# States stage of an FNet and RWKV-7 encoder on 8 cores: key factor before the decay scan, norm products in two parts, last tile's substitution row in its old turn

## Chip, cores and metric

The kernel is one program for all 8 cores of one Trainium2 chip. The metric is the device time of the slowest core in microseconds (us). TensorE is called PE here (its weight loads PEld), VectorE DVE, ScalarE ACT, GpSimd POOL and SyncE SP, as the profile does.

## What is computed

Two layers over 1024 positions of width 1024. The first mixes with a Fourier transform, the second with an RWKV-7 scan in both directions over 16 heads of 64; a gated feed-forward with a width-3 convolution follows each. The part that matters is the scan and what goes into it:

```
w_log = -softplus(-(w0 + tanh(xw @ w1) @ w2)) - 0.5;  decay = exp(-exp(w_log))
a_gate = sigmoid(a0 + (xa @ a1) @ a2)
kk = k * k_k;  kk = kk / max(norm(kk over a head), L2_EPS)
k_dir = k * (1 + (a_gate - 1) * k_a);  b_dir = kk * a_gate
for each position:                     # state is 64 x 64 for a head
    sa = state @ (-kk)
    state = state * decay + sa (x) b_dir + v (x) k_dir
    y = state @ r
```

## The kernel before

Each core owns 128 positions. The `states` stage computes, for both directions, what reaches them from the 14 other chunks of 64 positions (`NPOS` = 14, `LEN` = 896 positions). The channels go in 8 tiles of 128, that is 2 heads each (`KT` = 8). In a chunk the recurrence is solved as a triangular system of 64 x 64 blocks. Their 16 x 16 diagonal blocks are inverted row by row on DVE (`substitute`, 15 rows, two instructions a row), and the rest by matmuls (`merge`: M, Y0, Y1, Y2, Y3, O). `link` then carries the state through the 14 chunks.

The tiles run in a software pipeline written out by hand. `each_tile` goes over i = -2 to 8 (called turns here). In turn i tile i + 2 is prepared (`early`), tile i + 1 gets its Gram products `within("L")` and its substitution (`mid`), tile i is merged into operators (`late`), and the links of tile i - 1 are spread over the turn (`linked`). Each engine has its own `body` with its own fixed order; nothing is reordered when it runs, and a wait holds up all that is behind it on that engine.

The preparation of a tile crosses all engines:

- ACT squares the keys (`squares`). PE multiplies 7 blocks of 128 positions by the two-column `head` into `pa`, a sum for each of the two heads (7 blocks, 14 matmul records). ACT takes the root (`norm`), DVE clamps and inverts it (`V_NORM`), ACT spreads it to a wide tile `inv` (`A_WIDE`), PE turns `inv` by 7 products with the identity into `pa`, and DVE multiplies with the keys (`V_KK`, the keys' factor).
- PE makes the decay's low-rank product in two halves into `pw` (`low_rank(t, 0, ...)`, 512 and 384 columns). ACT takes a sigmoid of each (`grown(t, 0)`, `grown(t, 1)`), and DVE scans over the result (`V_SCAN`).
- When `V_KK` has read `pa`, PE puts the second low-rank product there (`low_rank(t, 1, pa, ...)`). ACT's sigmoid of it goes to DVE (`V_KA`) and POOL.

Between them lie the DMA round trips of the diagonal blocks on SP's queue: `send_blocks` writes L to DRAM and reads it back with one block a partition (`sub`). After row 15, `return_blocks` writes the inverses out and reads them into `DI`, which the M merge needs. The receptance products of the core's own positions (`receptance`) go into PE's turn after the second low-rank product. In turns 6 and 7 the preparation of the core's own positions takes the place of a tile's: `own_scan`, `own_norm`, `own_key` on DVE, `own_gates` and `own_decays` on ACT, `own_low_rank` on PE.

PE's order in a full turn: A, B, R and L products with a link after each (links 0 to 5), norm products, link 6, first half of `pw`, link 7, M, second half of `pw`, link 8, turned product, link 9, Y0, link 10, Y1, link 11, `pa` product, receptance, link 12, Y2, link 13, Y3, O. A and B count one link each and R and L two each. DVE's order around the change:

```
some(early, prepare, t, V_NORM)
some(early, prepare, t, V_SCAN)
some(mid, substitute, i + 1, range(1, 8))
some(early, prepare, t, V_KK)
...
for g in range(2):
    some(late, add, "Y1", Y1, i, g)
```

Row 15 of tile i is not with its other rows, but in the next turn, between the two takes of R. Lines of the profile: 2145 root, 2152 `inv`, 2026 sigmoid of `pw`, 2034 and 2039 the links' carries, 2020 M and Y0 copies (ACT); 2276 scan, 2279 `V_KK`, 2243 and 2247 substitution, 2255 Y additions, 2265 operators, 2364 the last step of `own_key`, 2207 bias, 2212 `hid_w` (DVE); 2684 norm products, 2486 and 2487 low-rank products, 2716 turned product, 2541 M and Y merges, 2558 links, 2597 receptance (PE).

Of the kernel before, what the change touches and what calls it, by code (L numbers as in the profile page):

```python
# [22 lines left out]
ALU = mybir.AluOpType  # L23
# [3 lines left out]
P = 128  # L27
D = 1024
S = 1024
KT = D // P  # L30
# [1558 lines left out]
def states(nc, sems, old_sems, put_sems, io, scr, fetch, keys, first, k_o, hn_o, wide_h, v_o, hid_o, r_o, g_o, early_tile, pc_o,  # L1589
# [5 lines left out]
    NTB = LEN // P  # L1595
# [23 lines left out]
    with Buffers(nc, "st", sems) as b:  # L1619
# [133 lines left out]
        A_SQ, A_NORM, A_WIDE, A_SG0, A_SG, A_AG, A_EP, A_EM, A_N = 1, 2, 3, 4, 5, 6, 7, 8, 8  # L1753
        V_NORM, V_SCAN, V_KK, V_KA, V_A, V_B, V_K, V_N = 2, 3, 4, 5, 6, 9, 10, 10
        P_GATE, P_KD, P_N = 1, 2, 2
# [48 lines left out]
        with nc.Block() as block:  # L1804
# [82 lines left out]
            def _(pool):  # L1887
# [54 lines left out]
                pool.memset(first[:, :, :], 0.0).then_inc(s["zero"], 1)  # L1942
                pool.wait_ge(s["set_v"], 4)

# [56 lines left out]
            def _(act):  # L2001
# [106 lines left out]
                def body(i, early, mid, late, linked):  # L2108
# [32 lines left out]
                    if i == KT - 1:  # L2141
                        own_gates(3)
                    if early:
                        act.wait_ge(s["sq"], t + 1)
                        act.activation(norm[:, :, :], pa[:, 0, 0:2 * NTB].rearrange("p (k h) -> p k h", h=2),
                                       ACT.Sqrt).then_inc(s["act"], 1)
                    steps(6)
                    if early:
                        act.wait_ge(s["dve"], V_N * t + V_NORM)
# [11 lines left out]
                    if late:  # L2161
                        take_merged("M", M, i)
                    if early:
                        grown(t, 1)
                    steps(8)
                    if i == KT - 2:
# [33 lines left out]
            def _(dve):  # L2200
                for dst in (raw_bias, raw_rows):
                    dve.memset(dst[:, :], 0.0).then_inc(s["blank"], 1)
                dve.wait_ge(s["set_a"], 2)
                for p0 in (32, 96):

                    r = slice(p0, p0 + 32)
                    dve.tensor_tensor(bias[r, :], raw_bias[r, :], f32(bias[r, :]), ALU.subtract).then_inc(s["set_v"], 1)
                dve.wait_ge(s["vec"], 32)
                dve.tensor_scalar(vec[:, 7, :], vec[:, 1, :], -1.0, 1.0, ALU.mult, ALU.add).then_inc(s["set_v"], 1)

                dve.wait_ge(s["c"], 32)
                dve.tensor_tensor(hid_w, hid_w, chunks(ag[:, :]), ALU.mult).then_inc(s["set_v"], 1)
                dve.tensor_tensor(hid_a, hid_a, chunks(ag[:, :]), ALU.mult).then_inc(s["set_v"], 1)
                dve.wait_ge(s["set_v"], 4)
                dve.wait_ge(s["mem"], MEM_FIRST)
# [204 lines left out]
                def body(i, early, mid, late, linked):  # L2420
# [10 lines left out]
                    some(late, take, "R", i, 0)  # L2431
                    some(late, substitute, i, range(15, 16))
                    some(late, take, "R", i, 1)
# [6 lines left out]
                    some(i == KT - 1, own_key, 1)  # L2440
                    some(early, prepare, t, V_NORM)
                    some(early, prepare, t, V_SCAN)
                    some(mid, substitute, i + 1, range(1, 8))
                    some(early, prepare, t, V_KK)
                    some(i == -2, own_inputs)
# [13 lines left out]
                    some(late, operator, i, 2)  # L2459
                    some(late, operator, i, 3)  # L2460
                    if i == KT - 2:
                        own_scan(0)
                        own_norm()
                        own_key(0)
# [10 lines left out]
            def _(pe):  # L2475
# [166 lines left out]
                def gate(tiles):  # L2642
# [8 lines left out]
                    if tiles.stop == KT:  # L2651
                        mm.then_inc(s["gate"], 1)

                def body(i, early, mid, late, linked):
                    t = i + 2
# [23 lines left out]
                    if early:  # L2679

                        pe.wait_ge(s["act"], A_N * t + A_SQ)
                        after(pe, s["act"], A_N * (t - 1) + A_AG)
                        for k in range(NTB):
                            mm = pe.matmul(pa[:, 0, 2 * k:2 * k + 2], sq[:, k * P:(k + 1) * P], head[:, :], start=True, stop=True)
                        mm.then_inc(s["sq"], 1)
                    if i == KT - 2:
# [6 lines left out]
                    if early:  # L2693
                        after(pe, s["act"], A_N * (t - 1) + A_SG)
                        after(pe, s["r_out"], i - 1)
                        pe.wait_ge(s["set_v"], 4)
                        low_rank(t, 0, pw, w2, hid_w, "pw", True, (0,))
                    one_link()
                    if i == 0:
# [3 lines left out]
                    if early:  # L2703
                        low_rank(t, 0, pw, w2, hid_w, "pw", True, (1,))
                    one_link()
# [6 lines left out]
                    if early:  # L2712

                        pe.wait_ge(s["act"], A_N * t + A_WIDE)
                        for k in range(NTB):
                            mm = pe.matmul(pa[:, k // 4, (k % 4) * P:(k % 4 + 1) * P],
                                           inv[:, k * P:(k + 1) * P], idn[:, :], start=True, stop=True)
                        mm.then_inc(s["pn"], 1)
                    one_link()
# [949 lines left out]
```

## Time and profile before

| | us |
|---|---|
| median of 3 runs | 1860.04 (1854.27 to 1860.16) |
| the profiled execution | 1866.54 |
| its span, slowest core (core 5) | 1864.8 |
| spans of the other cores | 1847.5 to 1862.9 |
| PE busy in the span | 1630.9 (87%) |
| DVE busy | 1146.7 (61%) |
| ACT busy | 700.0 (38%) |
| mean granted clock, core 5 | 0.880 |

Times in the rows are us from the start of the span. A granted clock of 1.00 is PE's 2.4 GHz, 0.50 is 1.2 GHz. A row of a timeline can be a run of equal instructions; then its duration is that of the run. The states stage of core 5 lies at about 1137 to 1605 us. Its turns i = 1, 2 and 3 are at about 1253 to 1300, 1300 to 1343 and 1343 to 1388.

### The profile page before, as it was taken

Reading aid. Unit: us, or ns where it says so; the run is one execution under the profiler, and the core shown is the slowest. Engines: PE = TensorE matmul, PEld = TensorE weight load, DVE = VectorE, ACT = ScalarE, POOL = GpSimd, SP = SyncE. Lnnn points to the kernel's source line nnn. Section 1 sums busy time; section 2 is a strip of 40 time slices with the busy share of each in tenths; the row PEclk is TensorE's granted clock in tenths of the full one; section 3 lists DMA queues with packets and bytes.
Section 4 is the critical chain, followed back from the end, with each engine's and each line's share of the span. In section 5 each row is a group of like instructions: output and inputs, shape, how many; then the busy total and the mean of one; then the engine's idle time right before and its main releaser. Section 6 shows DMA issues by size and latency. Waiting matters only on the chain. (4 is left out here: it accounts for less than half of the span.)

```text
span 1864.8 us, 31222 instructions; the slowest of 8 cores (1847.5 to 1864.8 us)
## 1 busy us (share of the span) xinstructions
PE 1630.9 (87%) x12733; PEld 1346.1 (72%) x12733; DVE 1146.7 (61%) x1782; ACT 700.0 (38%) x1215; POOL 538.0 (29%) x474
## 2 busy tenths in 40 slices
PE   4988999999999999998799893799989986666898
PEld 3787788878787878786578672577777775566897
DVE  7356765666666666667898912675555566665454
ACT  5223432322233233324456512434555553121243
POOL 0143455555555565541000144211112120400000
PEclk9697889999999999999799996677888877577999
DMA  7042021212121212125324054111111121226694
GB/s 215 12 133 62 16 64 34 68 35 68 35 68 34 68 34 68 34 58 136 114 45 113 23 157 141 27 32 31 40 37 38 39 56 26 45 30 194 219 307 144
DMA packets 209952, 144.54 MB, mean 78 GB/s; under 512 B 106527, under 2 KB 189599, under 8 KB 209810
## 3 DMA queue, kind: packets, MB, share of 16 engines
q1 hardware_dynamic: 202482, 125.23, 24.6%
q0 software_dynamic: 5152, 17.18, 3.1%
q8 instruction: 101, 1.65, 0.4%
q10 hardware_dynamic: 2176, 0.13, 0.1%
q14 instruction: 41, 0.34, 0.1%
HBM read 123.05 MB, written 19.47 MB: 76 GB/s over the span
## 5 line engine op out<-in xcount | busy, mean ns | idle before, releaser
L927 POOL TENSOR_TENSOR f_w_lo<-l_ff_w,f_w_hi 128x384 fp32r<-128x384 f32 x120 | 121.6, 1025 | 308.1 <-ACT f_w_hi L804 308.1
L109 PE MATMUL f_up<-l_x_hi,f_w_hi 128*128 128x512 f32 x372 | 149.3, 401 | 0.0
L110 PE MATMUL f_up<-l_x_lo,f_w_hi 128*128 128x512 f32 x372 | 148.5, 399 | 0.0
L111 PE MATMUL f_up<-l_x_hi,f_w_lo 128*128 128x512 f32 x372 | 148.4, 399 | 0.0
L109 PE MATMUL f_dn<-f_a_hi,f_wo_hi 128*128 128x512 f32 x320 | 128.6, 402 | 13.0 <-DVE everywhere L1122 13.0
L110 PE MATMUL f_dn<-f_a_lo,f_wo_hi 128*128 128x512 f32 x320 | 126.5, 395 | 0.0
L111 PE MATMUL f_dn<-f_a_hi,f_wo_lo 128*128 128x512 f32 x320 | 126.4, 395 | 0.0
L1122 DVE TENSOR_TENSOR everywhere<-f_dn,everywhere 128x512 f32<-128x512 f32 x176 | 113.2, 681 | 12.7 <-PE f_dn L111 12.0
L819 ACT ACTIVATE f_t<-f_up,l_taps 128x1024 f32<-128x1024 f32 x42 | 50.7, 1206 | 175.8 <-DVE f_up L1195 165.1
L804 ACT CAST f_w_hi<-l_ff_w 128x384 fp32r<-128x384 f32 x120 | 59.4, 512 | 91.3 <-PE f_dn L111 49.0
L1448 POOL DMA_INDIRECT scr_vt<-mp_out,mp_place x16 | 16.7, 1046 | 241.3 <-ACT mp_out L1399 238.9
L109 PEld LDWEIGHTS f_dn<-f_a_hi,f_wo_hi 128*128 128x128 f32 x320 | 61.2, 191 | 33.4 <-DVE everywhere L1122 21.2
L2034 ACT ACTIVATE st_SV<-st_pc,st_onward 64x64 f32<-64x64 f32 x208 | 63.9, 307 | 55.3 <-PE st_pc L2558 52.4
L109 PEld LDWEIGHTS f_up<-l_x_hi,f_w_hi 128*128 128x128 f32 x372 | 72.5, 195 | 15.3 <-issue 0.3
L110 PEld LDWEIGHTS f_up<-l_x_lo,f_w_hi 128*128 128x128 f32 x372 | 72.4, 195 | 15.3 <-issue 0.3
L111 PEld LDWEIGHTS f_up<-l_x_hi,f_w_lo 128*128 128x128 f32 x372 | 72.4, 195 | 15.0
L1100 DVE SCALAR_TENSOR_TENSOR f_t<-f_up,l_taps,f_t 128x1023 f32<-128x1023 f32 x42 | 53.9, 1283 | 29.3 <-ACT f_t L819 29.3
L109 PE MATMUL f_dn<-f_turned_x,f_w_hi 128*128 128x512 f32 x180 | 70.9, 394 | 0.3 <-POOL f_w_lo L927 0.3
L110 PE MATMUL f_dn<-f_turned_x,f_w_hi 128*128 128x512 f32 x180 | 70.8, 393 | 0.0
L111 PE MATMUL f_dn<-f_turned_x,f_w_lo 128*128 128x512 f32 x180 | 70.8, 393 | 0.0
L111 PEld LDWEIGHTS f_dn<-f_a_hi,f_wo_lo 128*128 128x128 f32 x320 | 61.3, 192 | 12.9
L110 PEld LDWEIGHTS f_dn<-f_a_lo,f_wo_hi 128*128 128x128 f32 x320 | 61.3, 192 | 12.1
(629 smaller groups left out, 4326.5 us busy)
## 6 DMA issues: line engine op xcount, KB each, us to landing
l_ff_w<-ffn_in SPq DMA_DIRECT2D x44, 512.0 KB, 7.1
everywhere<-ffn_in SPq DMA_DIRECT2D x16, 1024.0 KB, 13.8
l_ff_wo<-ffn_out SPq DMA_DIRECT2D x11, 1024.0 KB, 14.4
f_wo<-ffn_out SPq DMA_DIRECT2D x20, 512.0 KB, 7.2
l_ff_w<-ffn_in SPq DMA_DIRECT2D x6, 1024.0 KB, 13.9
fn_x<-fnet_fold SPq DMA_DIRECT2D x8, 512.0 KB, 5.9
fn_xr<-x_feat SPq DMA_DIRECT2D x8, 512.0 KB, 4.4
scr_h<-everywhere SPq DMA_DIRECT2D x8, 512.0 KB, 3.8
```

The source lines that it names most:

```text
L109: pe.matmul(out, whi, xhi, start=first, stop=False)
L110: pe.matmul(out, whi, xlo, start=False, stop=False)
L111: return pe.matmul(out, wlo, xhi, start=False, stop=last)
L804: act.copy(w_hi[:, slot(j, op), :], raw[op]).then_inc(s_whi, 1)
L819: act.activation(t[i][:, :].rearrange("p (a b) -> p a b", a=2), src, ACT.Identity, bias=c[:, k, 3:4], scale=c[:, k, 1:2]).then_inc(s_tap, 1)
L927: pool.tensor_tensor(w_lo[:, at, :], raw[op], f32(w_hi[:, at, :]), ALU.subtract).then_inc(s_wlo, 1)
L1100: dve.scalar_tensor_tensor(t[i][:, 1:S], flat[:, 0:S - 1], c[:, k, 0:1], t[i][:, 1:S], ALU.mult, ALU.add).then_inc(s_conv, 1)
L1122: dve.tensor_tensor(h[:, n, cc], dn[:, g % 4, :], h[:, n, cc], ALU.add).then_inc(s_add, 1)
L1448: pool.indirect_dma_start(scr["vt"], at, out[:, m % RS, :], None).then_inc(s_put[m % RS], 16)
L2034: act.activation(SV[q][half[hh], n + 1, hh, :], pc[half[hh], :], ACT.Copy, scale=onward[half[hh], t, n:n + 1]).then_inc(s["carry"], 1)
```

## The change

On DVE `V_KK` moves ahead of the scan. On PE the turned product moves directly behind M, and the second half of `pw` goes to where the turned product was; the norm products are cut, three blocks in the old place and four behind the first half of `pw`. On ACT link 6's carry goes ahead of the root, and the second sigmoid behind link 8's carry. For the last tile alone, row 15 goes behind the operators of turn 6, the turn of its other rows. At the start of the stage DVE does the two products with `ag` ahead of the two bias subtractions, and PE and POOL wait for all five operations instead of the first four. `squared(blocks)` and `turned(t)` are the old loops as functions.

```diff
-        V_NORM, V_SCAN, V_KK, V_KA, V_A, V_B, V_K, V_N = 2, 3, 4, 5, 6, 9, 10, 10
+        V_NORM, V_KK, V_SCAN, V_KA, V_A, V_B, V_K, V_N = 2, 3, 4, 5, 6, 9, 10, 10
...
-                pool.wait_ge(s["set_v"], 4)
+                pool.wait_ge(s["set_v"], 5)
...
+                    steps(6)
                     if early:
                         act.wait_ge(s["sq"], t + 1)
                         act.activation(norm[:, :, :], pa[:, 0, 0:2 * NTB].rearrange("p (k h) -> p k h", h=2),
                                        ACT.Sqrt).then_inc(s["act"], 1)
-                    steps(6)
-                    if early:
                         act.wait_ge(s["dve"], V_N * t + V_NORM)
...
+                    steps(8)
                     if early:
                         grown(t, 1)
-                    steps(8)
...
-                dve.wait_ge(s["set_a"], 2)
-                for p0 in (32, 96):
-
-                    r = slice(p0, p0 + 32)
-                    dve.tensor_tensor(bias[r, :], raw_bias[r, :], f32(bias[r, :]), ALU.subtract).then_inc(s["set_v"], 1)
                 dve.wait_ge(s["vec"], 32)
                 dve.tensor_scalar(vec[:, 7, :], vec[:, 1, :], -1.0, 1.0, ALU.mult, ALU.add).then_inc(s["set_v"], 1)
-
                 dve.wait_ge(s["c"], 32)
                 dve.tensor_tensor(hid_w, hid_w, chunks(ag[:, :]), ALU.mult).then_inc(s["set_v"], 1)
                 dve.tensor_tensor(hid_a, hid_a, chunks(ag[:, :]), ALU.mult).then_inc(s["set_v"], 1)
-                dve.wait_ge(s["set_v"], 4)
+                dve.wait_ge(s["set_a"], 2)
+                for p0 in (32, 96):
+
+                    r = slice(p0, p0 + 32)
+                    dve.tensor_tensor(bias[r, :], raw_bias[r, :], f32(bias[r, :]), ALU.subtract).then_inc(s["set_v"], 1)
+                dve.wait_ge(s["set_v"], 5)
...
-                    some(late, substitute, i, range(15, 16))
+                    some(late and i < KT - 1, substitute, i, range(15, 16))
...
                     some(early, prepare, t, V_NORM)
+                    some(early, prepare, t, V_KK)
                     some(early, prepare, t, V_SCAN)
                     some(mid, substitute, i + 1, range(1, 8))
-                    some(early, prepare, t, V_KK)
...
                     some(late, operator, i, 3)
+                    some(i == KT - 2, substitute, i + 1, range(15, 16))
...
+                def squared(blocks):
+                    for k in blocks:
+                        mm = pe.matmul(pa[:, 0, 2 * k:2 * k + 2], sq[:, k * P:(k + 1) * P], head[:, :], start=True, stop=True)
+                    if blocks.stop == NTB:
+                        mm.then_inc(s["sq"], 1)
+
+                def turned(t):
+                    pe.wait_ge(s["act"], A_N * t + A_WIDE)
+                    for k in range(NTB):
+                        mm = pe.matmul(pa[:, k // 4, (k % 4) * P:(k % 4 + 1) * P],
+                                       inv[:, k * P:(k + 1) * P], idn[:, :], start=True, stop=True)
+                    mm.then_inc(s["pn"], 1)
...
-                        for k in range(NTB):
-                            mm = pe.matmul(pa[:, 0, 2 * k:2 * k + 2], sq[:, k * P:(k + 1) * P], head[:, :], start=True, stop=True)
-                        mm.then_inc(s["sq"], 1)
+                        squared(range(0, 3))
...
-                        pe.wait_ge(s["set_v"], 4)
+                        pe.wait_ge(s["set_v"], 5)
                         low_rank(t, 0, pw, w2, hid_w, "pw", True, (0,))
+                        squared(range(3, NTB))
                     one_link()
...
                     if early:
-                        low_rank(t, 0, pw, w2, hid_w, "pw", True, (1,))
+                        turned(t)
                     one_link()
...
                     if early:
-
-                        pe.wait_ge(s["act"], A_N * t + A_WIDE)
-                        for k in range(NTB):
-                            mm = pe.matmul(pa[:, k // 4, (k % 4) * P:(k % 4 + 1) * P],
-                                           inv[:, k * P:(k + 1) * P], idn[:, :], start=True, stop=True)
-                        mm.then_inc(s["pn"], 1)
+                        low_rank(t, 0, pw, w2, hid_w, "pw", True, (1,))
                     one_link()
```

## Rows read from the trace of the kernel before

**Rows 1.** First line of the profile page: the span of the slowest core.

```profile
span 1864.8 us, 31222 instructions; the slowest of 8 cores (1847.5 to 1864.8 us)
```

**Rows 2.** ACT's sigmoid line, who waited for it: engine, tile, line: us, times.

```profile
  DVE st_once L2276: 58.2, 8
```

**Rows 3.** DVE in turn 3: start us, us, engine line op out<-in xcount [idle before <-releaser].

```profile
1363.50 2.02 DVE L2276 TENSOR_TENSOR_SCAN st_once<-st_reset,st_once 128x896 f32<-128x896 f32 x1 [8.52 <-ACT st_once L2026]
...
1370.19 1.14 DVE L2279 SCALAR_TENSOR_TENSOR st_once<-everywhere,st_vec,st_pa 128x896 f32<-128x896 f32 x1
1371.37 1.16 DVE L2255 TENSOR_TENSOR st_BT<-st_pm,st_mid 128x512 f32<-128x512 f32 x2
```

**Rows 4.** PE in turn 3, timeline.

```profile
1355.84 0.48 PE L2558 MATMUL st_pc<-st_SV,st_ops 128*64 128x64 f32 x4
1358.53 3.14 PE L2541 MATMUL st_pm<-st_DI,st_LF 64*64 64x64 f32 x56 [2.21 <-DMA st_DI<-scr_solved]
1361.59 0.91 PE L2486 MATMUL st_pw<-everywhere,st_low 128*128 128x384 f32 x2
...
1363.07 1.83 PE L2716 MATMUL st_pa<-st_idn,st_once 128*128 128x128 f32 x14
...
1371.38 1.86 PE L2486 MATMUL st_pa<-everywhere,st_low 128*128 128x512 f32 x2 [2.14 <-DVE st_once L2279]
...
1377.70 1.85 PE L2541 MATMUL st_pm<-st_BT,st_mid 64*64 64x64 f32 x56
```

**Rows 5.** DVE around the last tile, timeline.

```profile
1521.86 0.56 DVE L2265 TENSOR_TENSOR st_ops<-st_pm,st_one 128x384 f32<-128x384 f32 x1 [0.73 <-PE st_pm L2546]
...
1539.61 0.39 DVE L2247 TENSOR_REDUCE st_tri<-st_prod 112x15 f32<-112x225 f32 x1
...
1546.55 1.24 DVE L2364 SCALAR_TENSOR_TENSOR st_once<-l_own,st_once 128x1040 f32<-128x1040 f32 x1
1556.76 1.26 DVE L2255 TENSOR_TENSOR st_BT<-st_pm,st_mid 128x512 f32<-128x512 f32 x2 [8.97 <-PE st_pm L2541]
```

**Rows 6.** PE around the last tile, timeline.

```profile
1535.43 0.48 PE L2558 MATMUL st_pc<-st_SV,st_ops 128*64 128x64 f32 x4 [0.83 <-ACT st_SV L2034]
1547.10 3.25 PE L2541 MATMUL st_pm<-st_DI,st_LF 64*64 64x64 f32 x56 [11.19 <-DMA st_DI<-scr_solved]
```

**Rows 7.** PE in turns 1 and 2, timeline.

```profile
1281.70 1.13 PE L2486 MATMUL st_pa<-everywhere,st_low 128*128 128x512 f32 x2 [2.16 <-DVE st_once L2279]
...
1289.44 1.96 PE L2541 MATMUL st_pm<-st_BT,st_mid 64*64 64x64 f32 x56
...
1328.31 1.13 PE L2486 MATMUL st_pa<-everywhere,st_low 128*128 128x512 f32 x2 [0.97 <-DVE st_once L2279]
...
1333.05 1.85 PE L2541 MATMUL st_pm<-st_BT,st_mid 64*64 64x64 f32 x56
```

**Rows 8.** Stretch of turn 1: busy us of each engine, granted clock, DMA share, GB/s.

```profile
1284.00:1286.00 2.00, 2.00 (x7) 0.72 (x7) 0.00 (x0) 0.33 (x1) 0.00 (x0) 0.50 0.00 0
```

**Rows 9.** ACT in turn 3 and at the last tile, timeline.

```profile
1354.31 0.18 ACT L2145 ACTIVATE st_norm<-st_pa 128x14 f32<-128x14 f32 x1
...
1358.44 0.31 ACT L2039 ACTIVATE st_snap<-st_pc,st_decay 128x64 f32<-128x64 f32 x1
1360.54 0.59 ACT L2020 COPY st_mid<-st_pm 128x512 f32<-128x512 f32 x1 [1.78 <-PE st_pm L2541]
...
1538.96 0.64 ACT L2034 ACTIVATE st_SV<-st_pc,st_onward 64x64 f32<-64x64 f32 x2
```

**Rows 10.** DVE at the start of the stage, timeline.

```profile
1148.04 2.47 DVE L2207 TENSOR_TENSOR st_bias<-st_abk,st_bias 32x1024 fp32r<-32x1024 f32 x2 [7.40 <-ACT st_rows L2135]
...
1150.62 1.08 DVE L2212 TENSOR_TENSOR everywhere<-everywhere,st_once 128x896 f32<-128x896 f32 x1
```

**Rows 11.** SP's DMA issues at the start of the stage, timeline.

```profile
1143.97 0.43 SPq L1859 DMA_DIRECT2D st_low<-w  x1
```

**Rows 12.** DMA issues of 1137 to 1160: KB each, us to landing.

```profile
st_low<-w SPq DMA_DIRECT2D x1, 512.0 KB, 5.7
```

## The prediction

> **What bounds the kernel now.** I read the page first, for the span [rows 1]. The profiled execution took 1866.5 us, 1.7 us more than its span, and lies 6.5 us above the median of the runs shown (1860.04). The sum below is made against 1866.5, and the difference is then taken from 1860.04. The change touches only the states stage, about 1137 to 1605 us of the span, which is a pipeline over eight tiles with turns of some 41 to 48 us. The chain that ended last lies in the output stage and shows nothing of it, so I went by who waits for whom. VectorE (DVE) waits 58.2 us in all, in front of the decay scan, for ScalarE's sigmoid: 7 us a turn [rows 2]. That is no gain by itself. DVE idles elsewhere too, so what counts is what stands behind the scan.
>
> One turn, taken here as the turn i = 3 (1343 to 1388 us), shows it. On DVE the order is norm, scan, rows 1 to 7 of the substitution, the keys' factor (V_KK), then the Y1 additions: the scan starts at 1363.50 and V_KK only at 1370.19 [rows 3]. On TensorE (PE) what V_KK reads, the turned factors, is complete at 1363.07 + 1.83 = 1364.9, and the low-rank product for `pa`, which may not overwrite the bank before V_KK has read it, starts at 1371.38 after 2.14 us without work [rows 4]. From there PE runs into receptance and Y2 at 1377.70 nearly without a gap, and DVE waits for Y2. So from the M merge to O, PE is the path, and its one hole is the wait for V_KK. The M merge itself waits 2.21 us for the DMA of the solved blocks [rows 4], which starts after row 15 on DVE, and row 15 comes after O. The turn is therefore a loop: M to O on PE, then row 15, then a DMA, then M.
>
> The last tile is apart. Its row 15 ends at 1539.61 + 0.39 = 1540.0, behind the owners' norm and key work that follow the last operator at 1521.86 [rows 5], and its M merge waits 11.19 us on PE for that DMA [rows 6].
>
> **V_KK ahead of the scan, turned factors ahead of the second half of `pw`.** In turn 3 M ends at 1358.53 + 3.14 = 1361.7. The turned product follows at once, 1.83 us, to 1363.4. V_KK (1.14 us) then runs to 1364.6, in time in which DVE idles today. The link and the second half of `pw` (0.91 us from 1361.59 and its bias product) follow, so the sigmoid starts near 1365.1 and the scan near 1365.7, 2.2 us later than today [rows 3, 4]. Rows 1 to 7 no longer have V_KK behind them, so the Y1 additions come at 1371.37 + 2.2 - 1.14 = 1372.4 at the latest, and earlier where the rows wait for their blocks anyway. They feed Y2, which after the change would start at 1377.70 - 2.14 = 1375.6 or somewhat before. The cover is about 3 us; without it, each us would be given back one for one. Y0 and Y1 keep their place: the two products only change sides, and PE's work is the same.
>
> The PE wait that goes is 2.16, 0.97, 2.14, 2.13 and 2.14 us in the turns 1 to 5. The first three have rows [rows 4, 7]; the turns 4 and 5 repeat turn 3. That is 9.5 us, all on the loop.
>
> **The clock behind the wait.** In turn 2, where PE idles 0.97 us, the low-rank product and the receptance take from 1328.31 to 1333.05, 4.74 us. In turn 1, after 2.16 us without work, the same goes from 1281.70 to 1289.44, 7.74 us, and the granted clock is 0.50 (1.2 GHz) at 1284 to 1286; turn 3 takes 6.32 us [rows 4, 7, 8]. The turns 4 and 5 repeat 1 and 3 closely. The excess over 4.74 is 3.0 + 1.6 and the same again, 9.2 us. If the hole causes the fall, all of it goes; if the small gaps elsewhere cause it, none does. The row nearest is turn 2, with a short wait and no fall, so I take two thirds, 6 us, and keep 0 and 9.2 as the ends. The Trainium skill's page "TensorE: Matmul & The Clock Gate" (section "HAM oscillation — how this bites in real kernels") says that waits between bursts let the clock fall, so that the next burst starts slow. By that rule the sum would take the full 9.2.
>
> **The norm products split in two.** Three of seven columns stay before link 6, and four go behind the first half of `pw`. The PE work ahead of link 7 is the same in both orders and ends at 1355.84 in turn 3 [rows 4], so the square root comes there and not at 1354.31, 1.5 us later. Behind it stand the norm, the wide copy, a table load, the first sigmoid and link 7's carry on ScalarE (ACT), which today end at 1358.44 + 0.31 = 1358.75. They would end near 1360.3, just before the M copy starts (1360.54) [rows 9]. The turned product needs the wide copy by 1361.7 and has it near 1358. I cost the split at nothing. The cover is the wait for M. If it is gone, the M copies come late, and they have 4 us until Y0 needs their bank. What ACT does earlier (link 6's carry ahead of the root) only fills time. The second sigmoid behind link 8's carry costs at most that carry, 0.64 us, ahead of a scan that has cover.
>
> **The lead-in.** DVE's first operations change places: the products with `ag` now stand ahead of the two bias subtractions, and PE and POOL wait for all of them. The subtractions start at 1148.04 today and the `hid_w` product follows at 1150.62. In the new order `hid_w` must wait for `w2`, issued at 1143.97 and landed 5.7 us later, at 1149.7 [rows 10 to 12]. Then come 1.1 + 1.1 + 2.5 us, so PE starts near 1154.3, not 1151.8: 2.5 us late. POOL's gate work comes much later and does not feel it. The remaining norm columns also stand behind this wait. Against that, turned ahead of `pw` should save 1 to 2 us in each of the turns -1 and 0, where PE today waits for a sigmoid. I take +1 us for the lead-in, with -3 and +4 as ends.
>
> **Row 15 of the last tile in its old turn.** It now follows the last operator (1521.86 + 0.56) [rows 5], so its block is ready near 1523.4 and not at 1540.0. Today M starts 7.1 us after that. The new DMA would land near 1530.5, before PE is there: link 7 stands at 1535.43 [rows 6]. SyncE has nothing else queued ahead of it. So M starts near 1535.9, 11.2 us earlier. What is late next: link 8 waits for link 7's carry on ACT, which ends at 1539.6 behind the owners' exponentials [rows 9], and DVE is busy until 1546.55 + 1.24 = 1547.8 with the owners' keys [rows 5]. PE brings the first half of Y1 near 1547.5. The Y1 additions at 1556.76 [rows 5] therefore move to about 1548.2, a gain of 8.5 us. Bounds are 6.5, if PE stays at half clock until then, and 9.1, DVE's end. Everything behind hangs on these additions.
>
> **Sum.** 9.5 + 6 + 1 + 8.5 = 25 us. 1866.5 - 25 = 1841.5 for an execution like the profiled one, and 1860 - 25 = 1835 for the median.
>
> **Rivals.**
> - The clock stays as it is. Low stretches appear in other places of the turn too, in the norm products and M (1.2 GHz there: M's 3.14 us against 1.85 for a Y merge of the same count [rows 4]), where no long wait precedes. They may merely move. Then the 6 us are lost: 19 us, 1841. A second rule of the same page of the Trainium skill ("A second HAM failure mode: psum-queue depth-cycling") speaks for this, short idles between groups being enough to make the clock swing.
> - The later scan becomes the bound. If DVE is over 3 us later than I have it, Y2 waits for the Y1 additions in place of V_KK, and only the last tile and scraps remain: 8.5 + 2, about 1850. Against it: DVE idles long before Y2 today.
> - The last tile's wait only changes its name: M starts early, but the chain is held by DVE's keys, a carry or the owners' gates. At worst the 8.5 us become 2, 1842.
> - Slower. The clock falls more often: one low stretch of the kind in turn 1 costs 3.0 us. The sure part without the clock is 19 us, so it decides from more than six extra stretches over seven turns. With two in each turn, 14 x 3.0 - 19 = 23 us slower, 1883. Against it: nothing in the change makes PE idle more.
>
> **How the numbers follow.** The forecast has 0.55, the unchanged clock 0.20, the late scan 0.09, the renamed wait 0.08, slower 0.03, and 0.05 is left for more gain than the bounds. A measurement of this kernel can tell about 0.3% (5.6 us) from no change. Faster takes 0.94, within 0.3% 0.03, slower 0.03. The four bounds all at one end would give 13 or 32 us. The forecast's own range, with not all of them there at once, is 1829 to 1843. With the rivals down to the smaller gains and a little beyond the upper bounds, 1826 to 1849.
>
> **What would show it.** V_KK directly after the turned product, PE's wait before the `pa` product gone, receptance near 2.0 us in all turns; the scan still preceded by a wait, but with Y2's start some 2 to 4 us earlier after M; M of the last tile starting about 11 us earlier, with no DMA wait. Wrong would be: Y2 waiting for DVE, M copies starting late behind the first sigmoid, or the same share of low clock with the wait gone.

## The result and the profile after

The changed kernel takes 1833.45 us (median of 10 runs), the kernel before 1860.1 us beside it on the same chip: ratio 0.9853, 95% interval 0.9823 to 0.9884, that is 21.6 to 32.9 us less, 27.3 in the middle. 1835 was predicted, in a range of 1826 to 1849. The two medians are over all ten runs, one of them disturbed on each side; the ratios and all that follows compare undisturbed runs alone. The profiled execution took 1822.9 us. Its page begins so, to be held against [rows 1]:

```profile
span 1821.1 us, 31222 instructions; the slowest of 8 cores (1805.7 to 1821.1 us)
```

The spans of the profiled pair lie 43.7 us apart, more than the medians, because the states stage also began 13.8 us earlier on core 5 (first operation at 1125.00, before 1138.79). That start lies before anything the change touches, and it scattered between 1112 and 1148 us from run to run and from core to core. So I measure the stage by itself, from DVE's first memset of `st_abk` to POOL's last gather into `l_first`. As the middle of the eight cores it falls from 464.9 to 433.2 us. The columns behind it split the stage at the starts of the M merges of turn 0 and turn 6. All are middles of the eight cores (the mean of the fourth and fifth value), in us; the expectations of e5, e7 and e8 were written with 246.6 and 85.0 for the kernel after, where the table has 246.4 and 84.8.

| kernel | ratio to before, 95% | stage | start to M of turn 0 | turns 0 to 6 | M of turn 6 to the end |
|---|---|---|---|---|---|
| before | 1 | 464.9 | 83.3 | 269.9 | 111.4 |
| after | 0.9853 (0.9823 to 0.9884) | 433.2 | 84.8 | 246.4 | 101.8 |
| e1 row 15 alone | 0.9930 (0.9905 to 0.9956) | 454.2 | 84.3 | 269.5 | 100.2 |
| e2 after, row 15 as before | 0.9902 (0.9874 to 0.9929) | 448.2 | 84.9 | 249.6 | 113.2 |
| e3 keys' factor alone | 0.9872 (0.9836 to 0.9908) | 446.5 | 85.3 | 249.2 | 110.2 |
| e4 after, old setup | 0.9819 (0.9796 to 0.9842) | 431.6 | 83.1 | 247.5 | 101.8 |
| e5 before, hole half filled | 0.9972 (0.9930 to 1.0013) | 453.1 | 83.0 | 260.4 | 110.2 |
| e6 after, hole put back | 0.9972 (0.9935 to 1.0010) | 457.5 | 84.8 | 270.6 | 101.1 |
| e7 after, products unsplit | 0.9870 (0.9814 to 0.9925) | 429.9 | 81.6 | 246.7 | 101.8 |
| e8 e7 and old setup | 0.9788 (0.9758 to 0.9817) | 430.0 | 80.9 | 246.9 | 101.8 |
| e9 two edits alone | 0.9873 (0.9814 to 0.9933) | 434.6 | 84.9 | 249.2 | 101.5 |
| e10 after again | 0.9851 (0.9800 to 0.9902) | 434.0 | 84.9 | 248.0 | 101.6 |
| e11 small fills | 0.9837 (0.9798 to 0.9876) | 431.3 | 82.8 | 247.0 | 101.7 |

What the turns lost shows in one view of each trace. From M of turn 0 to M of turn 6 on core 5, before and then after: window; its length; busy us and number of PE, its weight loads, DVE, ACT and POOL; granted clock, DMA share, GB/s.

```profile
1225.74:1495.01 269.27, 248.44 (x4171) 198.84 (x4171) 153.29 (x328) 140.40 (x312) 49.15 (x34) 0.84 0.19 38
```

```profile
1212.96:1462.65 249.69, 239.44 (x4171) 198.02 (x4172) 147.80 (x326) 140.05 (x311) 45.66 (x34) 0.87 0.21 41
```

PE idles 20.8 us before and 10.3 after, and the same 4171 matmuls take 9.0 us less, at a higher mean clock. In the middle of the eight cores PE's idle time falls from 21.1 to 10.9 us and its busy time at a granted clock of 0.50 from 82.8 to 55.9 us. At half clock a product takes up to twice as long (the first half of `pw` 2.08 us against 1.12), so the 26.9 us less of it are worth up to 13.4 us. With the 10.2 of idle time that makes 23.6, and 23.5 were measured: some 10 us of the turns were idle time and 13 were clock.

**The turn.** DVE in turn 3 of the kernel after (start us, us, engine, line, operation, tiles; idle before and what ended it):

```profile
1341.78 1.15 DVE L2277 SCALAR_TENSOR_TENSOR st_once<-everywhere,st_vec,st_pa 128x896 f32<-128x896 f32 x1 [5.96 <-PE st_pa L2662]
1343.78 2.02 DVE L2274 TENSOR_TENSOR_SCAN st_once<-st_reset,st_once 128x896 f32<-128x896 f32 x1 [0.85 <-ACT st_once L2026]
```

and PE in the same turn:

```profile
1330.51 2.08 PE L2485 MATMUL st_pw<-everywhere,st_low 128*128 128x512 f32 x2
...
1335.45 3.25 PE L2540 MATMUL st_pm<-st_DI,st_LF 64*64 64x64 f32 x56
1338.64 3.03 PE L2662 MATMUL st_pa<-st_idn,st_once 128*128 128x128 f32 x14
...
1347.43 1.12 PE L2485 MATMUL st_pa<-everywhere,st_low 128*128 128x512 f32 x2
...
1352.17 1.85 PE L2540 MATMUL st_pm<-st_BT,st_mid 64*64 64x64 f32 x56
```

Against [rows 3, 4]: the keys' factor comes 0.1 us behind the last turned product and takes 1.15 us of DVE's idle time. The scan is still behind a wait, now 0.85 us. The product into `pa` starts without one. From M to Y2 it is 1352.17 - 1335.45 = 16.7 us instead of 19.2. What was expected of this turn is there. What was not is that the M merge and what stands ahead of it run at the low clock: the first half of `pw` takes 2.08 us, where it takes 1.12 in turn 2, and M takes 3.25. So M, which waited 2.21 us for its DMA before [rows 4], waits for PE here.

DVE's waits on core 5 show where its idle time went, against [rows 2] (tile and line waiting, who ended it: us, times, longest):

```profile
DVE st_once L2277 <- PE st_pa L2662: 42.3, 8, 6.3
...
DVE st_once L2274 <- ACT st_once L2026: 7.1, 8, 1.3
```

The 58.2 us in front of the scan have become 42.3 in front of the keys' factor and 7.1 in front of the scan. In front of these two operations DVE idles only 8.8 us less than before, while the stage of this core is 31.1 us shorter. The sum of DVE's waits did not price the change. PE's hole and what followed it did.

**The last tile.** DVE, against [rows 5]:

```profile
1486.71 0.56 DVE L2263 TENSOR_TENSOR st_ops<-st_pm,st_one 128x384 f32<-128x384 f32 x1 [0.74 <-PE st_pm L2545]
...
1487.76 0.39 DVE L2245 TENSOR_REDUCE st_tri<-st_prod 112x15 f32<-112x225 f32 x1
...
1511.34 1.24 DVE L2362 SCALAR_TENSOR_TENSOR st_once<-l_own,st_once 128x1040 f32<-128x1040 f32 x1
1512.49 1.15 DVE L2253 TENSOR_TENSOR st_BT<-st_pm,st_mid 128x512 f32<-128x512 f32 x2
```

PE, against [rows 6]:

```profile
1500.41 3.25 PE L2540 MATMUL st_pm<-st_DI,st_LF 64*64 64x64 f32 x56
...
1504.84 3.69 PE L2596 MATMUL st_pw<-l_own,everywhere 128*64 128x130 f32 x32
```

Counted from the last operator, M comes at +13.7 us instead of +25.2, with no DMA wait. The Y1 additions come at +25.8 instead of +34.9, and nothing precedes them but DVE's own work: they start where the owners' keys end.

**The lead-in.** DVE's first product with `ag`, and PE, at the start of the stage, against [rows 10]:

```profile
1136.54 1.09 DVE L2205 TENSOR_TENSOR everywhere<-everywhere,st_once 128x896 f32<-128x896 f32 x1 [9.48 <-DMA st_low<-w]
```

```profile
1141.18 2.08 PE L2485 MATMUL st_pw<-everywhere,st_low 128*128 128x512 f32 x2 [11.81 <-DVE st_bias L2211]
...
1143.91 1.86 PE L2655 MATMUL st_pa<-st_head,st_once 128*128 128x2 f32 x8
```

The first half of `pw` starts 16.2 us into the stage, before 13.0. Four of the seven norm products of the first tile stand behind it, so ScalarE's root starts at 1145.81, 20.8 us into the stage, before 10.5 (core 5).

### The profile page after: what moved, and what is told of

Read it like the earlier page. It is cut to its first block and busy times, and to the rows that moved or that the text cites. A ratio compares the mean times of both kernels' runs of the same rounds, so it can differ in the third digit from the quotient of the medians.

```text
span 1821.1 us, 31222 instructions; the slowest of 8 cores (1805.7 to 1821.1 us)
## 1 busy us (share of the span) xinstructions
PE 1595.9 (88%) x12733; PEld 1324.4 (73%) x12733; DVE 1141.9 (63%) x1782; ACT 698.5 (38%) x1215; POOL 529.2 (29%) x474
## 5 line engine op out<-in xcount | busy, mean ns | idle before, releaser
L109 PE MATMUL f_dn<-f_a_hi,f_wo_hi 128*128 128x512 f32 x320 | 127.4, 398 | 13.4 <-DVE everywhere L1122 13.4
L1177 DVE TENSOR_TENSOR f_up<-f_up,f_t 128x512 f32<-128x512 f32 x20 | 14.0, 700 | 90.6 <-PE f_up L111 89.9
L870 ACT COPY f_t<-f_dn 128x512 f32<-128x512 f32 x20 | 11.7, 587 | 153.5 <-PE f_dn L111 149.5
## 6 DMA issues: line engine op xcount, KB each, us to landing
everywhere<-ffn_in SPq DMA_DIRECT2D x16, 1024.0 KB, 11.2
l_ff_w<-ffn_in SPq DMA_DIRECT2D x6, 1024.0 KB, 11.8
```

The source lines that it names most:

```text
L109: pe.matmul(out, whi, xhi, start=first, stop=False)
L870: act.copy(one, dn[:, 0, :]).then_inc(s_copy, 1)
L1177: dve.tensor_tensor(c11, c11, one, ALU.add).then_inc(s_sum, 1)
```

## The experiments

Each is a small edit of one of the two kernels. e1 to e4, e5 to e7 with e9, and e8 with e10 and e11 ran on one chip each, beside the kernel before.

**e1: row 15 alone.** The kernel before with this edit:

```
-   some(late, substitute, i, range(15, 16))
+   some(late and i < KT - 1, substitute, i, range(15, 16))
...
    some(late, operator, i, 3)
+   some(i == KT - 2, substitute, i + 1, range(15, 16))
```

> The kernel before, with row 15 of the last tile alone moved into turn 6. Theory (the last tile's part is a term of its own, held by DVE's end in the forecast): the Y1 additions of the last tile come 9.1 us after their old time counted from the last operator of turn 6 (34.9 us before, 25.8 after the whole change), and the whole kernel gains 8.5 to 9.1 us. Rival (the wait only changes its name, or needs the faster turns ahead of it): M starts earlier, but the gain is 2 us or less.

Measured: 11.2 us less behind the M of turn 6 and nothing in the turns (269.5), whole 0.993, some 13 us. The Y1 additions come 9.1 us earlier, as forecast, but the edit is worth 11 us, not 8.5 to 9.1.

**e2: all but row 15.** The kernel after with those two lines as before.

> The changed kernel, with row 15 of the last tile back behind the owners' work in turn 7. Theory (the parts add): it loses 9 us against the changed kernel, so it is 18 to 20 us under the kernel before; the M merge of the last tile waits 11 us for its DMA again. Rival (the loop's gain was partly paid by the last tile): the difference to the changed kernel is over 12 us or under 5.

Measured: the turns keep most of their gain (249.6), the end loses it (113.2). Between with and without row 15 the end differs by 11.4 us, not 9. The stages differ by 15.0 us, over the bound of the rival, but most of the rest, 3.2 us, lies in the turns 0 to 6, whose code is the same in both kernels; the ratios differ by 0.0049, 9 us. The whole, 0.9902, and that of e1 add to 0.9832, against 0.9853 (0.9823 to 0.9884) for both: within the intervals the two parts add.

**e3: only DVE's order.** The kernel before with the keys' factor ahead of the scan, old orders of PE, ACT and setup:

```
-   V_NORM, V_SCAN, V_KK, V_KA, ... = 2, 3, 4, 5, ...
+   V_NORM, V_KK, V_SCAN, V_KA, ... = 2, 3, 4, 5, ...
...
    some(early, prepare, t, V_NORM)
+   some(early, prepare, t, V_KK)
    some(early, prepare, t, V_SCAN)
    some(mid, substitute, i + 1, range(1, 8))
-   some(early, prepare, t, V_KK)
```

> The kernel before, with one part alone: on DVE the keys' factor goes ahead of the scan, PE and ACT keep their old orders (second half of pw before the turned product). Theory (the gain is the place of the keys' factor on DVE; PE's swap only lets the factor start 1.6 us earlier): the keys' factor ends near 1366.0 where PE reaches the pa product at 1369.2, so the wait goes here too, with the low clock behind it; 15 to 19 us under the kernel before in the turns, scan 1.2 us later than before. Rival (the swap on PE is needed): PE still waits 1 us or more for the keys' factor in turns 1 to 5, and the gain is under 8 us.

Measured: from M of turn 0 to M of turn 6 PE's wait ahead of the `pa` product is 0.00 us on every core (9.4 to 12.4 before), and the turns take 249.2 us, 20.7 less, more than the 15 to 19 expected, of the 23.5 that the whole change takes off. This one line carries the turns. PE's exchange of the turned product with the second half of `pw` is not needed for it. In the lead-in the line costs something: the first scan starts 23.3 us into the stage instead of 18.9 (middle of the cores), and M of turn 0 comes at 85.3 us.

**e4: the setup as before.** The kernel after with the two bias subtractions of the setup ahead of the products with `ag` again, and the waits of PE, POOL and DVE on four of the five operations, as before.

> The changed kernel, with the setup of the stage in its old order (bias subtractions ahead of the products with ag, waits for four operations). Theory (the products wait for w2 and stand ahead of the subtractions): the first half of pw starts some 13 us after the stage's first instruction and not 16.2, and the time falls by 2 to 3 us more. Rival (what is late next is the gather of the owners' rows, or DVE's owners' work): the first half of pw starts earlier, but the first M merge does not, and the time is the same as with the change.

Measured: the first half of `pw` starts 11.7 us into the stage and not 14.4 (middle of the cores), and the M of turn 0 comes at 83.1 us instead of 84.8. The new order of the setup costs nearly 2 us as the change stands.

**e5: work in the hole.** The kernel before, with one more product of 512 columns ahead of PE's wait, its result not used:

```
    if early and 1 <= i <= 5:
        pe.wait_ge(s["act"], A_N * t + A_SG)
        pe.matmul(pw[:, :], w2[:, t * P:(t + 1) * P], hid_w[:, 0:8, :], start=True, stop=True)
    if early:
        pe.wait_ge(s["dve"], V_N * t + V_KK)
```

> The kernel before, with one thing added: in turns 1 to 5 TensorE does one more product of 128 x 512 (some 1.1 us at the full clock; into a tile that nobody reads then, its result is not used) in the hole before it waits for the keys' factor; VectorE's order is the old one. The change's saving in the turns (M of turn 0 to M of turn 6: 269.9 before, 246.6 after) is larger than the waits that went (9.8 us). Theory, the hole calls the low clock: with the hole filled the receptance behind it takes 2.0 us in all turns, M of turn 0 to M of turn 6 falls by 3 to 9 us, the whole by 0.2 to 0.5%. Rival, the low clock comes by the turns' own work or by the fall of all engines' load: the receptance still takes 3 us and more in some turns, the time stays within 0.2%. Third, VectorE's lateness is what moves all: the time stays although the clock rises, since the additions behind the keys' factor set the end of each turn.

PE on core 5 in turn 2 of that kernel (L2730 is the added product):

```profile
1309.63 1.12 PE L2730 MATMUL st_pw<-everywhere,st_low 128*128 128x512 f32 x2
1311.84 1.13 PE L2486 MATMUL st_pa<-everywhere,st_low 128*128 128x512 f32 x2 [1.08 <-DVE st_once L2279]
...
1316.58 1.85 PE L2541 MATMUL st_pm<-st_BT,st_mid 64*64 64x64 f32 x56
```

Nothing was taken away, 5 x 1.1 us were added, and the turns are 9.5 us shorter (260.4). From the `pa` product to Y2, 4.74 us at the full clock [rows 7], the kernel before needs 6.3 to 8.8 us in 25 of its 40 turns (five on each of eight cores), 6.52 in the mean. These 25 come behind waits of 1.88 to 3.16 us, the other 15 behind waits of 0 to 1.51. The filled one waits 0 to 1.92 us, in half of the turns 1.07 to 1.13, and needs 4.6 to 4.8 in all 40. Length alone does not decide near the border: the wait of 1.92 us was harmless here, one of 1.88 us in the kernel before was not. (6.52 - 4.74) x 5 = 8.9 us of slow clock went with the hole. Over the six turns PE idles 3.4 us less than before and has 5.6 us more to do, and its busy time at half clock falls from 82.8 to 60.5 us, worth 11 us: that makes the 9.5, within 1 us. The whole time shows it faintly (-13 to +2 us), the stage clearly.

**e6: the hole put back.** The kernel after, where the `pa` product in turns 1 to 5 also waits for DVE's first Y1 addition:

```
+   if early and 1 <= i <= 5:
+       pe.wait_ge(s["md"], MD_N * i + m_taken["Y1", 0][1])
```

> The kernel after, with one wait added: in turns 1 to 5 TensorE's product into pa also waits for VectorE's first Y1 addition, so that a hole of 2 us or so stands again in each of them, while the keys' factor is made as early as in the kernel after. Theory, hole plus clock: M of turn 0 to M of turn 6 rises by the five holes (10 to 12 us) and by up to 9 us of low clock behind them, the receptance again takes over 3 us in some turns; the whole is 0.6 to 1.1% above the kernel after. Rival, holes alone: 10 to 12 us, receptance 2.0 us in all turns. Second rival, the gain came from VectorE being earlier with the scan and additions and not from TensorE's wait: the time stays within 0.2% of the kernel after.

PE on core 5 in turn 3, and a stretch behind the wait (busy us of PE, its weight loads, DVE, ACT, POOL; granted clock, DMA share, GB/s):

```profile
1341.23 2.01 PE L2485 MATMUL st_pa<-everywhere,st_low 128*128 128x512 f32 x2 [3.23 <-DVE st_BT L2253]
...
1349.12 1.85 PE L2540 MATMUL st_pm<-st_BT,st_mid 64*64 64x64 f32 x56
```

```profile
1343.00:1345.00 2.00, 2.00 (x4) 0.78 (x3) 0.00 (x0) 0.00 (x0) 0.00 (x0) 0.50 0.00 0
```

In five turns PE idles 11.8 us more (middle of the cores), and the turns are 24.2 us longer. From the `pa` product to Y2 39 of 40 turns need 6.3 us and more, all 40 have 6.77 in the mean: (6.77 - 4.74) x 5 = 10.2 us. 11.8 + 10.2 = 22 of the 24.2. A hole of 2.4 us costs about double its length here. The gain of the change in the turns is gone (270.6, before 269.9; whole 0.9972), although DVE makes the keys' factor as early as in the kernel after: the gain came through PE.

**e7: the products unsplit.** The kernel after with all seven norm products ahead of link 6:

```
-   squared(range(0, 3))
+   squared(range(0, NTB))
...
    low_rank(t, 0, pw, w2, hid_w, "pw", True, (0,))
-   squared(range(3, NTB))
```

> The kernel after, with all seven norm products back ahead of link 6 (the split undone, everything else as after). Theory of the prediction: the split is worth nothing either way, since the wide copy waits for VectorE's normalising and that for the root, which waits for the last of the seven products; moving four of them ahead of the first half of pw brings the root forward by at most the 1.2 us of the products ahead of it and M back by as much: within 2 us (0.1%) of the kernel after. Rival, the split shortens the links' wait: 3 to 6 us slower than the kernel after in M of turn 0 to M of turn 6. Rival, the split delays the root: 3 to 6 us faster.

Measured: in the turns nothing (246.7 and 246.4), as forecast there. But the M of turn 0 comes 3.2 us earlier, at 81.6 us. ScalarE's root of the first tile, on core 5:

```profile
1147.89 0.18 ACT L2146 ACTIVATE st_norm<-st_pa 128x14 f32<-128x14 f32 x1
```

That is 11.0 us into the stage (its start is at 1136.86), in after 20.8.

**e8: unsplit, and the setup as before.** e4 and e7 in one kernel.

> The kernel after with the seven norm products back ahead of link 6 and the setup in its old order. The kernel with the first of these alone had its first M 3.4 us earlier in the stage than the kernel after (81.6 against 85.0 us, middle of the cores), the one with the second alone 2.0 us (83.1). Theory A, both are one delay: four of the seven norm products stand behind the first half of pw, which waits for VectorE's setup, and only the setup's new order makes that wait long; the norm products taken out of there, the root no longer depends on it. Then the first M stays at 81 to 82 us and the whole comes out as with the unsplit products alone. Theory B, the two add: first M at 79.5 to 80, stage 427.5 us. Both: 0.984 or below to the kernel before, 0.1 to 0.4% under the kernel after on the same chip.

Measured: M of turn 0 at 80.9 us, stage 430.0, as e7 (429.9). That is nearer to Theory A (81 to 82) than to Theory B (79.5 to 80): split and setup order are mostly one delay. It does not settle it. The cores of one run lie up to 7 us apart there (78.2 to 85.3), so 0.7 us between e7 and e8 decides nothing, and with the old setup too the split costs 2.2 us (e4 against e8), so the new setup is not all that makes it dear. It has the lowest ratio of all, 0.9788 (0.9758 to 0.9817). Its ratio lies 0.0063 below that of e10 on the same chip, some 12 us and more than expected, with intervals that just touch. Of these 12 us the stage explains 4; the rest, if it is more than scatter, lies outside the stage and stays open.

**e9: the two edits alone.** e1 and e3 in one kernel: the old orders of PE, ACT and setup.

> The kernel before with two edits alone: the keys' factor ahead of the scan on VectorE and row 15 of the last tile back in its old turn. Old order of the setup, old orders on TensorE and ScalarE. Theory: these two edits make all of the gain (they gave 20.7 us in the turns and 11.2 us at the end when made alone), the others are worth nothing and the setup's new order costs about 2 us: ratio to the kernel before 0.981 to 0.984, at least as fast as the kernel after. Rival: the new orders of TensorE and ScalarE are worth 3 us that only show together with the end's saving: 0.984 to 0.988.

Measured: 0.9873, stage 434.6, with the turns at 249.2 and the end at 101.5. These two edits give 30.3 of the 31.7 us of the stage. The middle of the ratio lies where the rival had it, but its interval reaches over both expectations, so the ratio does not tell them apart. The stage says what the orders of PE and ACT are worth. In the turns PE idles 13.7 us here and 15.0 in e3, with the new orders 10.6 to 11.1 (after, e2, e4, e10), so they save some 3 us; the time at half clock scatters too much to add to it. In the lead-in they are worth 4 us, 84.9 here against 80.9 in e8, and in the kernel after the split and the new setup take these 4 us away again (84.8).

**e10: the kernel after again.**

> The kernel after, unchanged, on the chip of these runs. Ratio to the kernel before 0.985, stage near 433 us, first M near 85 us; it shows how far the ratios of the other runs of this call stand from the change itself.

Measured: 0.9851, stage 434.0, M of turn 0 at 84.9. The stage repeats within about 1 us and the turns within 1.6. Over kernels whose code for a piece is the same, M of turn 0 comes at 84.8 to 84.9 us (after, e2, e6, e10) or 83.0 to 84.3 (before, e1, e5), and the turns take 246.4 to 249.6 us (after, e2, e4, e10). This is the scale for small differences in the table.

**e11: small idles filled.** e7 with three products of 128 columns in turns 1 to 5, in the small waits ahead of the next groups, their result not used:

```
def fill():
    if early and 1 <= i <= 5:
        after(pe, s["act"], A_N * (t - 1) + A_SG)
        after(pe, s["r_out"], i - 1)
        pe.matmul(pw[:, 0:128], w2[:, 0:P], hid_w[:, 0:2, :], start=True, stop=True)
```

> The kernel after with the norm products unsplit and, in turns 1 to 5, three small products of 128 columns on TensorE (0.28 us each at the full clock; their result is not used), ahead of the second diagonal group and of both receptance groups, where TensorE now waits 0.17, 0.30 and 0.27 us for ScalarE. The turns of that kernel take either 38.5 to 40 or 41.5 to 43.5 us, the longer ones with a stretch of low clock from the groups for the next tile's blocks through the norm products and M. Theory, short idles call that stretch too: filled, the longer turns become rarer and M of turn 0 to M of turn 6 falls from 246.7 by 3 to 10 us. Rival, only waits of a microsecond and more matter, the low stretch comes from elsewhere: M of turn 0 to M of turn 6 stays or rises by up to 1 us, whole time within 0.2% of the unsplit kernel.

Measured: turns 247.0, nothing gained, as the rival said. Three fills are 0.84 us of work for 0.74 us of waits. Longer turns are now near 42.2 us and not 43.2, but more of them are long; the sum is the same. PE is busy at half clock for 49.5 us of the six turns, in e7 for 54.0, a difference no larger than that between after and e10 (55.9 and 61.6). What calls the low stretch that is left was not found.

## Why the prediction was right, and where it missed

**The wait ahead of `pa`, 9.5 us.** Right. From M of turn 0 to M of turn 6 it is 0.00 us on every core of after; it was 9.4 to 12.4 us there, 10.5 in the middle. The agreement of the sizes is in part luck: in the turns 1 to 5, which the 9.5 counts on core 5, the middle of the cores is 8.1, and turn 0, which it does not count, adds 2.6.

**The clock behind it, 6 us with 0 and 9.2 as ends.** The mechanism is shown by e5 and e6; this term of the sum was mis-sized. All 40 turns of after need 4.74 us from the `pa` product to Y2, which is 8.9 us, and over the whole of the turns the clock gave some 13 us. The reason given for two thirds, turn 2 with a wait of 0.97 us and no fall, was evidence for the full end and not against it. It shows that a short wait is harmless, and e5, which shortens them to 1.92 us at most, confirms just that. The Trainium skill's page "TensorE: Matmul & The Clock Gate" (section "HAM oscillation — how this bites in real kernels") lets the clock fall at waits between bursts. The trace agrees, also for waits shorter than those of the page's own case: 8.9 us here, 10.2 us when e6 puts the hole back. The rival by which the low stretches merely move is refuted: behind the wait they are gone, and PE's busy time at half clock fell by 26.9 us in all. Low stretches ahead of M remain, as in turn 3, and there the turn gained nothing: from the M of turn 2 to that of turn 3 it is 43.2 us on core 5, before 42.7. The six such intervals of that core gained -0.5 to 7.5 us each. "Receptance near 2.0 us in all turns" holds in the turns 1 to 5; in turn 7 the first of its two receptances took 3.69 us on core 5.

**The turns together.** 9.5 + 6 was forecast, 15.5 us. 23.5 came (21.9 in e10): 10.2 of PE's idle time and 13.4 of clock, 8.9 of it behind the `pa` product and 4.5 elsewhere in the turn, where the prediction had put nothing. Why the clock fell less often there too stays open; e3, without the new orders of PE and ACT, has it as well (busy at half clock 53.7 us, before 82.8).

**The cover of DVE.** Right in the turns: the scan starts 8.3 us after M in turn 3, before 5.0, so 3.4 us later and not the 2.2 forecast, and Y2 still waits for nothing. The rival of the late scan did not come. V_KK ran where DVE idled.

**The lead-in, +1 us.** This step failed. M of turn 0 came 1.5 us later, not 1 us earlier. The late start of PE was seen (2.5 us forecast, 3.2 measured), and the prediction even names the norm columns behind it. But it did not carry this on: "I cost the split at nothing" was worked out for turn 3 only, where the wait for M covers it. In turn -2 there is no M, and the four products behind `pw` hold the root, and with it the wide copy, the turned product and the keys' factor. e7 gives that its price, 3.2 us. With the products unsplit the lead-in gains 1.7 us, near the +1 forecast. Two more sizes were off there. The keys' factor ahead of the scan was costed only where the scan has cover; in the lead-in it holds the first scan back by 4.4 us, and M of turn 0 comes at 84.9 and 85.3 us in e9 and e3, against 83.0 to 84.3 in the three kernels with the old lead-in. The new orders of PE and ACT gave 4 us (e9 against e8), the upper end of the 1 to 2 us in each of two turns.

**The last tile, 8.5 us with 9.1 as the upper end.** Right in the mechanism: M earlier with no DMA wait (by 11.5 us, 11.2 forecast), and DVE's keys the next to hold the Y1 additions, which come 8.1 to 9.3 us earlier on the eight cores, 9.1 in the middle. The size missed: 11.2 us in e1, 11.4 between e2 and after. Missing from the prediction is what PE does while DVE is busy: the receptance of the last tile stands between Y1 and Y2. Before, it ran behind Y1, beside the additions, and Y2 came after it. Now PE mostly has it done when the additions come, as on core 0 of after:

```profile
1506.35 1.15 DVE L2253 TENSOR_TENSOR st_BT<-st_pm,st_mid 128x512 f32<-128x512 f32 x2
1508.37 1.26 DVE L2253 TENSOR_TENSOR st_mid<-st_pm,st_mid 128x512 f32<-128x512 f32 x2 [0.87 <-PE st_pm L2540]
```

From the first additions to the next it is 2.0 us on seven of eight cores, before 3.9 on all; core 5, where another receptance, ahead of Y0, took 3.69 us at half clock and made all behind it later, has 3.3. In e1 it is 2.0 on three cores only and 3.2 to 3.9 on the other five; some of its 11.2 us lies ahead of the last operator of turn 6, where the cores differ by up to 5 us. The prediction followed the chain to one operation and said that everything behind hangs on it. What hung on PE got shorter too.

**The whole.** 25 us was forecast and 27.3 measured, but the stage fell by 31.7. By its pieces PE's idle time was too small by 0.7, the clock by 7.4 and the end by 1.1 (9.6 in the whole change, since that piece is 1.8 us longer in e2 than before). Against these stands the lead-in, too good by 2.5. 25 + 9.2 - 2.5 = 31.7 us. The whole time, with its interval of 22 to 33 us, can't tell 25 from 31; the pieces can. So that the forecast lies near the middle of the measured time is in part luck.

## What to carry to other kernels

Look for the one hole in the engine that carries the loop, not for the longest wait in the list. The longest one here, 58 us of DVE, shrank by 9 us; a hole of 2 us a turn on PE was worth 4 us a turn, since the matmuls behind it ran slow too. Before you cost an edit at nothing in a pipeline, redo it for the first and the last turn, where the work that covers it is missing. And where a wait is passed to a second engine, ask what the first one can get done meanwhile.

## What the runs showed of the hardware

Adding work can save time: five products of 1.1 us in a hole took 9.5 us off the turns (e5), since the work behind the shorter hole ran at the full clock (2.4 GHz), and behind the longer one in 25 of 40 turns partly at half of it (1.2 GHz). In the window of e6 above the clock is 0.50 while PE is busy all 2.00 us, 1.8 us and more after the wait has ended, so the price is paid behind the hole and appears in no list of waits. Low stretches also come with no wait over 0.31 us ahead of them: the first L products for the next tile in turn 3 of after start at 1324.53 on core 5 and take 1.76 us for 28 matmuls, where the 28 R products of the same shape take 1.03 at 1323.15. Filling small waits of 0.17 to 0.30 us (e11) did not shorten the turns. A second rule of the same page of the Trainium skill ("A second HAM failure mode: psum-queue depth-cycling") blames short idles between groups; no run here shows it.
